# Finer dependency records for three scratch tiles of an attention and retention block

**Trace summary.** How to read it: one execution, slowest core, us unless ns; L and a number is a source line. 1 busy time by engine, 2 the same in 40 slices (tenths; PEclk the granted TensorE clock), 3 DMA queues, 4 the chain that set the end, 5 groups by cost and what they waited for, 6 DMA issues and landing times.

```text
span 4093.4 us, 76990 instructions; the slowest of 8 cores (4084.1 to 4093.4 us)
## 1 busy us (share of the span) xinstructions
PE 2971.6 (73%) x22272; PEld 1676.8 (41%) x22272; DVE 1788.7 (44%) x6238; ACT 2205.2 (54%) x5317; POOL 313.4 (8%) x693
## 2 busy tenths in 40 slices
PE   1666677777777777778866667777777787777786
PEld 0333344444444444444433333444444444444443
DVE  1555554545444443432155555545454444443311
ACT  0233444555656666767722344554565666667774
POOL 4100000000000000000000000000000000000000
PEclk9777887788888988987678788878888888888856
DMA  7000010000000000000010110000000000000001
GB/s 126 23 28 33 33 38 28 33 28 33 23 28 33 22 28 17 33 18 17 1 38 33 37 39 31 36 22 32 29 33 22 28 22 28 22 28 17 22 1 37
DMA packets 44323, 121.49 MB, mean 30 GB/s; under 512 B 5520, under 2 KB 13840, under 8 KB 43920
## 3 DMA queue, kind: packets, MB, share of 16 engines
q1 hardware_dynamic: 38160, 106.06, 7.5%
q0 software_dynamic: 5760, 10.50, 1.6%
HBM read 93.50 MB, written 33.55 MB: 31 GB/s over the span
## 4 chain that ended last, share of the span: by engine, by line
PE 56%; DVE 15%; issue 14%; ACT 8%; POOL 4%; DMA 1%; DVEq 1%; ACTq 0%; POOLq 0%; another core or an unknown queue 0%
PE pj L419 24%; PE pO L632 11%; PE pS L608 10%; ACT PT L620 6%; PE pj L669 4%; DVE pj L686 2%; POOL smB L528 2%; PE ptr L381 2%; DMA W<-w_in 1%; DVE smC L637 1%; DVE mixed L639 1%; PE pj L516 1%; POOL smD L682 1%; DVE mixed L547 1%; ACT junk L675 1%
## 5 line engine op out<-in xcount | busy, mean ns | idle before, releaser
L620 ACT ACTIVATE PT<-pS,biasm 128x256 bf16<-128x256 f32 (+1 forms) x4352 | 1734.0, 468 | 1128.6 <-PE pO L632 992.7
L419 PE MATMUL pj<-W,uT 128*128 128x512 bf16 (+1 forms) x4608 | 1263.4, 407 | 258.8 <-DVE mixed L547 161.5
L632 PE MATMUL pO<-VA,PT 128*128 128x65 bf16 x8448 | 894.5, 206 | 509.9 <-DVE smC L637 187.8
L632 PEld LDWEIGHTS pO<-VA,PT 128*128 128x128 bf16 x8448 | 632.3, 104 | 940.9 <-issue 832.0
L608 PE MATMUL pS<-QT,KT 128*128 128x256 bf16 (+1 forms) x4352 | 968.1, 307 | 0.0
L419 PEld LDWEIGHTS pj<-W,uT 128*128 128x128 bf16 x4608 | 408.4, 107 | 661.5 <-issue 452.7
L608 PEld LDWEIGHTS pS<-QT,KT 128*128 128x128 bf16 x4352 | 414.9, 109 | 277.7 <-issue 90.6
L669 PE MATMUL pj<-WO,mixT 128*128 128x512 bf16 x1024 | 270.0, 391 | 57.2 <-DVE mixT L662 47.0
L637 DVE RECIPROCAL smC<-pO 128x1 f32<-128x1 f32 x512 | 82.2, 160 | 389.4 <-PE pO L632 385.8
L528 POOL TENSOR_TENSOR smB<-smB,negh 128x1 f32<-128x1 f32 x256 | 140.2, 548 | 1172.6 <-DVE smB L525 794.5
L538 ACT ACTIVATE pj<-pj,smB 128x128 f32<-128x128 f32 x112 | 48.3, 432 | 252.0 <-DVE smB L532 251.8
(11 more groups left out here) (80 smaller groups left out, 2819.5 us busy)
## 6 DMA issues: line engine op xcount, KB each, us to landing
big<-x SPq DMA_DIRECT2D x128, 512.0 KB, 4.5
y<-big SPq DMA_DIRECT2D x64, 512.0 KB, 2.7
W<-w_in POOLq DMA_DIRECT2D x32, 256.5 KB, 28.1
cst<-cossin SPq DMA_DIRECT2D x64, 64.0 KB, 3.9
WO<-w_out POOLq DMA_DIRECT2D x8, 256.0 KB, 53.7
g2t<-g SPq DMA_DIRECT2D x1, 512.0 KB, 9.5
dT_s<-dT SPq DMA_DIRECT2D x1, 256.0 KB, 5.5
qdec_s<-qdec SPq DMA_DIRECT2D x1, 256.0 KB, 8.2
```

The source lines that it names most:

```text
L419: S.op("PE", lambda e, kc=kc: e.matmul(pj[p][:, 0:ncols], lhsT=U[:, kc, :], rhs=W[:, kc, c0:c0 + ncols], start=(kc == 0), stop=(kc == 7)), ...
L620: S.op("ACT", lambda e, dst=dst, pt_=pt_, h=h, j=j, lo=lo: e.activation(out=PT[:, pt_, lo:256], in_=dst[:, lo:256], func=AF.Exp, scale=0.1 ...
L632: S.op("PE", lambda e, pt_=pt_, h=h, j=j, q=q, iq=iq: e.matmul(pO[q][:, 0:65], lhsT=PT[:, pt_, q * 128:(q + 1) * 128], rhs=VA[:, j, h, :], ...
```

**Timings so far.**

- time, median of 2 runs: 4095.44 us (4093.74 to 4097.15)
- profiled execution: its time; its span: 4095.03 us; 4093.4 us (cores 4084.1 to 4093.4)
- mean granted TensorE clock, by core: 0.826 to 0.829
- busy: PE, ACT, DVE: 2971.6 us (73%), 2205.2 us (54%), 1788.7 us (44%)
- chain that ended last: PE 56%, DVE 15%, issue 14%, ACT 8%, POOL 4%

**Task.**

```python
def reference(x, pre_norm_gain, w_in, fox_forget_bias, w_out, post_norm_gain):   # x: (16, 4096, 1024)
    u = rms_norm(x, pre_norm_gain[0])
    proj = einsum('bsd,de->bse', u, w_in[0])                  # 4104 columns
    fq, fk, fv, fz, ff, rq, rk, rv, rz = split(proj, ...)     # 512 each, ff 8
    fox = forgetting_attention(fq, fk, fv, ff + bias)         # 8 heads of 64, causal softmax
    fox = fox * silu(fz)
    ret = retention(rotary(rq), rotary(rk), rv)               # 4 heads of 128, chunkwise, group norm
    ret = ret * silu(rz)
    out = einsum('bse,ed->bsd', concatenate([fox, ret]), w_out[0])
    return x + rms_norm(out, post_norm_gain[0])

def rotary(x, pos):   # x1, x2: the halves of each head
    return concatenate([x1 * cos - x2 * sin, x1 * sin + x2 * cos])
```

**Patch.** The single record of `qk` becomes four (q or k half, first or second output of the rotation), that of `th` two (first and second product), and that of `mixed`'s retention half one per head. Every reader and writer names the parts that it touches. The operations, their order on each engine and their shapes stay as they are. Left out of the diff here: the reads and writes of `kd` and of the two tanh gates, which name all parts of what they touch.

```diff
-        qk_r = Res("qk")
+        qk_r = [[Res(f"qk{a}_{b}") for b in range(2)] for a in range(2)]
...
-        th_r = Res("th")
+        thA_r, thB_r = Res("thA"), Res("thB")
+        th_r = [thA_r, thB_r]
...
-        mixr_r = [Res(f"mixr{k}") for k in range(4)]
+        mixr_r = [[Res(f"mixr{k}_{h}") for h in range(4)] for k in range(4)]
...
                 S.op("PE", lambda e, c=c: e.transpose(out=ptr[pt][:, c, :], in_=src[:, c * 128:(c + 1) * 128], identity=ident[:, :]),
-                     reads=[src_r, cr["ident"]], writes=[ptr_r[pt]])
+                     reads=(src_r[c // 4] if isinstance(src_r, list) else [src_r]) + [cr["ident"]], writes=[ptr_r[pt]])
...
-                S.op("DVE", lambda e: e.tensor_tensor(out=t1, in0=x1, in1=cosv, op=ALU.mult), reads=rd, writes=[th_r])
-                S.op("DVE", lambda e: e.tensor_tensor(out=t2, in0=x2, in1=sinv, op=ALU.mult), reads=rd, writes=[th_r])
-                S.op("DVE", lambda e: e.tensor_tensor(out=o1, in0=t1, in1=t2, op=ALU.subtract), reads=[th_r], writes=[rot_r])
-                S.op("DVE", lambda e: e.tensor_tensor(out=t1, in0=x1, in1=sinv, op=ALU.mult), reads=rd, writes=[th_r])
-                S.op("DVE", lambda e: e.tensor_tensor(out=t2, in0=x2, in1=cosv, op=ALU.mult), reads=rd, writes=[th_r])
-                S.op("DVE", lambda e: e.tensor_tensor(out=o2, in0=t1, in1=t2, op=ALU.add), reads=[th_r], writes=[rot_r])
+                oh = rot_r[col0 // 512]
+                S.op("DVE", lambda e: e.tensor_tensor(out=t1, in0=x1, in1=cosv, op=ALU.mult), reads=rd, writes=[thA_r])
+                S.op("DVE", lambda e: e.tensor_tensor(out=t2, in0=x2, in1=sinv, op=ALU.mult), reads=rd, writes=[thB_r])
+                S.op("DVE", lambda e: e.tensor_tensor(out=o1, in0=t1, in1=t2, op=ALU.subtract), reads=[thA_r, thB_r], writes=[oh[0]])
+                S.op("DVE", lambda e: e.tensor_tensor(out=t1, in0=x1, in1=sinv, op=ALU.mult), reads=rd, writes=[thA_r])
+                S.op("DVE", lambda e: e.tensor_tensor(out=t2, in0=x2, in1=cosv, op=ALU.mult), reads=rd, writes=[thB_r])
+                S.op("DVE", lambda e: e.tensor_tensor(out=o2, in0=t1, in1=t2, op=ALU.add), reads=[thA_r, thB_r], writes=[oh[1]])
...
-            copy_from_psum(qk[:, 0:512], pj[pq][:, :], [pj_r[pq]], [qk_r])
+            copy_from_psum(qk[:, 0:512], pj[pq][:, :], [pj_r[pq]], qk_r[0])
...
-            S.op("DVE", lambda e: e.tensor_copy(out=qk[:, 512:1024], in_=pj[pk][:, :]), reads=[pj_r[pk]], writes=[qk_r])
+            S.op("DVE", lambda e: e.tensor_copy(out=qk[:, 512:1024], in_=pj[pk][:, :]), reads=[pj_r[pk]], writes=qk_r[1])
...
                     S.op("DVE", lambda e, h=h, RB=RB: e.tensor_tensor(out=mixed[g % 4][:, 512 + h * 128:512 + (h + 1) * 128], in0=RB[:, 128:256],
                                                                       in1=gret[:, h * 128:(h + 1) * 128], op=ALU.mult),
-                         reads=[RB_r, gret_r], writes=[mixr_r[g % 4]])
+                         reads=[RB_r, gret_r], writes=[mixr_r[g % 4][h]])
...
-                     reads=[mixf_r[pb], mixr_r[pb], cr["ident"]], writes=[ptr_r[pt]])
+                     reads=[mixf_r[pb]] + mixr_r[pb] + [cr["ident"]], writes=[ptr_r[pt]])
```

More of the change, by code:

```diff
@@ L458, in stage_B @@
                                                            scalar1=kdec[:, h:h + 1], scalar2=None, op0=ALU.mult),
-                     reads=[rot_r, cr["kdec"]], writes=[kd_r[h]])
+                     reads=rot_r[1] + [cr["kdec"]], writes=[kd_r[h]])
             yield
@@ L463, in stage_B @@
             prz = proj(3592, 512)
-            S.op("ACT", lambda e: e.activation(out=th[:, :], in_=pj[prz][:, :], func=AF.Tanh, scale=0.5), reads=[pj_r[prz]], writes=[th_r])
+            S.op("ACT", lambda e: e.activation(out=th[:, :], in_=pj[prz][:, :], func=AF.Tanh, scale=0.5), reads=[pj_r[prz]], writes=th_r)
             S.op("DVE", lambda e: e.scalar_tensor_tensor(out=gret[:, :], in0=th[:, :], scalar=1.0, in1=pj[prz][:, :],
-                                                         op0=ALU.add, op1=ALU.mult), reads=[th_r, pj_r[prz]], writes=[gret_r])
+                                                         op0=ALU.add, op1=ALU.mult), reads=th_r + [pj_r[prz]], writes=[gret_r])
             yield
@@ L586, in stage_B @@
             pz = proj(1536, 512)
-            S.op("ACT", lambda e: e.activation(out=th[:, :], in_=pj[pz][:, :], func=AF.Tanh, scale=0.5), reads=[pj_r[pz]], writes=[th_r])
+            S.op("ACT", lambda e: e.activation(out=th[:, :], in_=pj[pz][:, :], func=AF.Tanh, scale=0.5), reads=[pj_r[pz]], writes=th_r)
             S.op("DVE", lambda e: e.scalar_tensor_tensor(out=gfox[g % 4][:, :], in0=th[:, :], scalar=1.0, in1=pj[pz][:, :],
-                                                         op0=ALU.add, op1=ALU.mult), reads=[th_r, pj_r[pz]], writes=[gfox_r[g % 4]])
+                                                         op0=ALU.add, op1=ALU.mult), reads=th_r + [pj_r[pz]], writes=[gfox_r[g % 4]])
         def stage_C(mg):
```

**Predicted.** The chain of waits was put on TensorE for 56%, VectorE 15%. Of 69 us VectorE savings, about 12 us was on the path, 10 us after later waits: 4086 us, between 4068 and 4097, with chance 0.965 of staying within 2%.

**Outcome.** About level: a run takes 0.42% less time than it did.

The kernel with the change takes 0.9958 of the time before (95% interval 0.9944 to 0.9971, 4095.5 us before), about 17 us less.

A forecast was written before the change was run, and what follows sets the result against it.

The forecast's parts named there:

- The price of one wait: VectorE operation of 0.42 us waiting for the one before it: removing that wait is worth about 0.18 us of VectorE.
- the 46 us forecast for the rotations: VectorE time from 256 removed waits in 128 rotations, where the second product no longer waits for the first, twice over.
- The 23 us for the second head's writes to `mixed`: VectorE time from one wait lost at the second head's write in each of 128 retention pairs: some 23 us.
- The 9 us forecast for its waits for the rotation's last product: TensorE's 28 waits (14.8 us) for the rotation's last PSUM read each shrink by at most 0.36 us: about 9 us.
- The 3 us for the reciprocal: Of 187.8 us behind the attention's reciprocal, a small part is VectorE finishing a rotation first: put at 3 us.
- counting nothing for `mixed` and `qk`: No gain: behind `mixed` (161.5 us) the next product takes the first head's buffer; `qk` waits' cause is nearly always long past.
- the 12 us of the forecast's sum: Gain on the path, about 12 us in sum, before a little is lost to later waits.
- about 2 us for losses: A little of the 12 us sum is lost to later waits, leaving 10 us, 0.25%.
- The rival: TensorE, waiting less, gets a clock below 0.826; products stretch by more than is won: about 4100 us; no separate chance given.

**Why the prediction was about right, and where its size was off.**

The forecast was 10 us less, within 2%; measured were about 17 us less, ratio 0.9958 (0.9944 to 0.9971).

- **The price of one wait was right.** The forecast took 0.18 us of VectorE for a wait on its own previous operation. The second product of a rotation started 0.53 us after the first before the change and 0.34 us after it, 0.19 us a wait; a rotation, from its first start to its last, went from 2.64 to 2.25 us, so that the 46 us forecast for the rotations were 128 x 0.39 = 50. The 23 us for the second head's writes to `mixed` were about 15 (idle time before these writes 33.2 to 24.0 us, their busy time 73.9 to 67.9): the split of `mixed` takes out 56 waits and not 128, because where VectorE also normalises the head, the write still waits for that.
- **The main cause is this shorter rotation.** With the record of `th` split alone, the span was 4078.5 us instead of 4090.8, at the same granted clock (0.827). When, on top of the whole change, the rotation also got a second scratch tile and all four products came ahead of the sums, it shrank to 1.66 us and the span to 4036.3 us. Neither `mixed` nor `qk` split alone made the kernel faster.
- **A step that failed: the wait for `mixT` was not in the sum.** Where TensorE paid for the rotation was only half seen. The 9 us forecast for its waits for the rotation's last product came in: 14.8 us fell to 4.5, and to 6.0 with `th` split alone. Missing was the wait for `mixT`, the transposed input of the output projection, which VectorE writes right behind a rotation in 59 of 64 tiles: 47.0 us in 26 waits before, 36.5 us after, 38.3 with `th` split alone. By the forecast's own working, 26 waits that can each shrink by the 0.39 us that a rotation lost, that is about 10 us, as much as the largest term it had.
- **The 3 us for the reciprocal came from another place.** They were put down to VectorE finishing a rotation first. But the attention's second product waits in turn for the reciprocal, the exponentials and a write to `mixed`, and these three waits together stay at 397 us with `th` split alone. They fall to 390, in the whole change measured twice, and to 391 with `th` and `mixed` split. That this part of the sum looks borne out is luck.
- **The other step that failed: counting nothing for `mixed` and `qk`.** The reason given for `mixed`, that the next product takes the buffer of the pair's first head, is borne out: that wait stayed (161.5 us before, 169.5 after, or 170.0 and 169.5 with the wait for ScalarE's step on the same tile), and with `mixed` split alone the kernel didn't gain (ratio 1.002, 0.9972 to 1.0068). For `qk` too: alone it gave TensorE's waits nothing (996 us in sum with and without it). But beside the split of `th` each brought something, spans of 4071.2 us with `mixed` and 4069.2 us with `qk` against 4078.5 with `th` alone, and 4067.7 with all three. The forecast added terms as if each acted alone. For `mixed` the 6 to 7 us of the attention's waits are a part of it; why these two pay only together with a shorter rotation stays open, and the pairs were measured on another chip than `th` alone.
- **That 10 us came so near to 17 is in part luck.** TensorE's idle time fell by 39 us in the mean (1121 to 1124 us before, 1076 to 1092 after) and its waits in sum from 996 to 957, three times the 12 us of the forecast's sum; but its busy time grew by 22 us (2963 to 2972 before, 2979 to 3002 after) for the same matmuls, where the forecast allowed about 2 us for losses.
- **The rival was there, at part of its size.** A lower granted clock was named as the way to lose all: in the profile of after the cores show 0.813 to 0.824 instead of 0.826 to 0.829. It did not stay: measured again, the whole change had a mean clock of 0.827 against 0.828 before, and nearly the same span (4067.7 us, 4065.6 at the first measurement at 0.822). With `qk` split alone the kernel took 18 us more, and on one core the loss is nearly all of this kind: 20.3 us longer over the compared stretches, 19.5 of them busier TensorE, at a clock lower by 0.02 where it lost. On another core, at nearly the clock of before, that kernel was still 14 us longer, so the clock is not the whole of its cost, and why it falls there was not found.

The Trainium skill, "VectorE: DVE Perf Modes", section "The DRAIN you can't avoid", says of chained copies that a semaphore after each one costs nothing extra. This case's trace does not agree where an operation waits on the one right before it: the same two products, same sizes, start 0.53 us apart with a wait between them and 0.34 us without, and the measurement decides. In the same section the Trainium skill says that a next operation that is not held starts earlier; the trace agrees, with the second product's start 0.08 us before the first one's end. In its section "Rules for kernel authors" the Trainium skill advises to minimise the count of operations, not of semaphores; here the count stayed as it was, and 256 waits fewer, with `th` split alone, made the span 12 us shorter.

The Trainium skill, "Perfetto Trace Analysis", section "DVE / Act Engine Instruction (TENSOR_ADD, Activation, etc)", says that a VectorE record ends with the acknowledged write, and that the semaphore is visible to all engines only after that. The trace is in line with it: where a wait remains, the next operation starts 0.107 us (13.7 us over 128) after the record's end; no run here shows what fills this time.

**What to carry to other kernels.**

A wait of an engine on its own previous operation is worth looking for where the two touch different parts of a tile: here it cost 0.19 us for each operation of 0.42 us, and giving the parts records of their own, or the values tiles of their own, removes it. Where the wait is needed, another operation put in between hides it: with all four products first, every step inside the rotation was 0.33 or 0.34 us. Only a part of the freed time reaches the end (12 us of 128 x 0.39 = 50 us of VectorE, with `th` split alone), so look for what stands next in the engine's queue, not only for who waits on the operation itself. For changes of half a per cent, read the granted clock beside each span, and don't add up parts measured alone.

**What the runs showed that was not expected.**

Taking 90 waits out, with `qk` split alone, made the kernel slower by 18 us in span (ratio 1.0047, 1.0008 to 1.0086). The mean granted clock, over the dies that spans are taken from, lay between 0.822 and 0.828 in all these variants, each with the same TensorE work, and the cores of a single execution can differ by more: with `qk` split alone core 2 had 0.832 and took 4094.2 us, core 7 had 0.818 and took 4116.2 us.
